# Hybrid attention / DeltaNet block on eight cores: the opening, the gates, the own products and the last period rearranged

**Profiler page.** One profiled execution on the slowest core, in us unless ns is written; L12 is line 12 of the kernel. 1 busy time (PEld: TensorE's weight loads), 2 busy tenths in 40 slices (PEclk: granted clock), 3 DMA queues, 4 the chain that ended last, 5 costly groups with the idle time before them and its releaser, 6 DMA issues.

```text
span 1267.6 us, 16285 instructions; the slowest of 8 cores (1255.7 to 1267.6 us)
## 1 busy us (share of the span) xinstructions
PE 1142.0 (90%) x5952; PEld 952.0 (75%) x5952; DVE 772.1 (61%) x1968; ACT 504.1 (40%) x887; POOL 409.6 (32%) x320
## 2 busy tenths in 40 slices
PE   5376678599999999999999999999999999999795
PEld 3354457487888788888888888888888888887673
DVE  3898976944854486448644771378136813681676
ACT  6666553132523242324333432343233323332654
POOL 1212222421345134512441254115511451144334
PEclk9798889789999999999999999999999999999898
DMA  8989804333155314531453133113411341139474
GB/s 270 317 272 300 293 9 125 95 99 92 43 149 142 99 43 114 169 101 42 112 163 116 43 103 106 49 43 100 109 44 40 98 118 36 48 92 241 139 256 137
DMA packets 61041, 157.48 MB, mean 124 GB/s; under 512 B 7305, under 2 KB 7305, under 8 KB 55457
## 3 DMA queue, kind: packets, MB, share of 16 engines
q1 hardware_dynamic: 60962, 156.44, 40.9%
HBM read 155.30 MB, written 1.12 MB: 123 GB/s over the span
## 4 chain that ended last, share of the span: by engine, by line
PE 74%; DVE 14%; DMA 5%; ACT 4%; issue 2%; POOL 0%; SPq 0%; ACTq 0%; DVEq 0%; POOLq 0%
PE ps L654 49%; PE ps L702 5%; DVE ada L1187 4%; PE ps L699 2%; DMA ada<-in_w_mod 2%; PE ps L850 2%; PE ps L756 2%; PE ps L742 2%; DMA own_raw<-in_w_own 2%; PE ps L828 1%; DVE small L1377 1%; PE ps L816 1%; PE ps L752 1%; ACT ada L900 1%; PE ps L771 1%
## 5 line engine op out<-in xcount | busy, mean ns | idle before, releaser
L654 PE MATMUL ps<-h_hi,wr_hi 128*128 128x512 f32 x1008 | 341.0, 420 | 41.1 <-DVE h_lo L1200 30.2
L569 POOL TENSOR_TENSOR wr_lo<-w_raw,wr_hi 128x512 fp32r<-128x512 f32 x120 | 160.8, 1340 | 509.5 <-ACT wr_hi L916 509.5
L654 PE MATMUL ps<-h_lo,wr_hi 128*128 128x512 f32 x1008 | 317.8, 397 | 0.0
L654 PE MATMUL ps<-h_hi,wr_lo 128*128 128x512 f32 x1008 | 314.3, 393 | 0.0
L654 PEld LDWEIGHTS ps<-h_hi,wr_hi 128*128 128x128 f32 x1008 | 175.4, 192 | 75.8 <-issue 51.6
L574 POOL TENSOR_TENSOR own_lo<-own_raw,own_hi 128x512 fp32r<-128x512 f32 x128 | 166.9, 1316 | 182.4 <-ACT own_hi L924 181.9
L654 PEld LDWEIGHTS ps<-h_hi,wr_lo 128*128 128x128 f32 x1008 | 191.5, 190 | 44.1
L654 PEld LDWEIGHTS ps<-h_lo,wr_hi 128*128 128x128 f32 x1008 | 191.8, 190 | 42.7
L924 ACT ACTIVATE own_hi<-own_raw 128x512 fp32r<-128x512 f32 x128 | 80.2, 630 | 197.1 <-DMA own_raw<-in_w_own 194.2
L1021 ACT ACTIVATE small<-ps 128x128 f32<-128x128 f32 x64 | 17.7, 277 | 250.9 <-PE ps L771 250.9
L916 ACT ACTIVATE wr_hi<-w_raw 128x512 fp32r<-128x512 f32 x120 | 74.9, 625 | 70.4 <-DMA w_raw<-in_w_main 70.3
(11 more groups left out here) (242 smaller groups left out, 1858.6 us busy)
## 6 DMA issues: line engine op xcount, KB each, us to landing
ada<-in_w_mod SPq DMA_DIRECT2D x32, 1024.0 KB, 14.7
own_raw<-in_w_own SPq DMA_DIRECT2D x128, 256.0 KB, 4.0
w_raw<-in_w_main SPq DMA_DIRECT2D x126, 256.0 KB, 2.7
mixed<-in_w_gate SPq DMA_DIRECT2D x64, 256.0 KB, 3.3
wo_raw<-in_w_out SPq DMA_DIRECT2D x32, 512.0 KB, 9.4
x_rows<-in_x_all SPq DMA_DIRECT2D x8, 1024.0 KB, 17.1
rows_bc<-rows_scratch SPq DMA_DIRECT2D x16, 512.0 KB, 5.8
own_raw<-in_w_main SPq DMA_DIRECT2D x6, 256.0 KB, 10.2
```

What stands on the lines that cost most here:

```text
L569: pool.tensor_tensor(wr_lo[:, i % W_RING, :, :], w_raw[:, i % W_RING, :, :], wr_hi[:, i % W_RING, :, :].bitcast(F32), ALU.subtract).then_i ...
L654: mm = pe.matmul(half(to, g), w, half(h[:, kt, :], g), start=(kt == 0 and n == 0), stop=(kt == KT - 1 and n == 2))
```

**Starting point.**

| what | value |
|---|---|
| median of 3 runs | 1268.13 us (1267.12 to 1273.0) |
| the profiled execution | 1269.31 us, span 1267.6 us on the slowest core |
| PE, DVE, ACT, POOL busy, share of span | 90%, 61%, 40%, 32% |
| begin | the last PE step of it ends at about 168 us |
| bytes moved in 0 to 170 us | 46.05 MB; 335 GB/s in the stretch 50 to 80 us |
| PE busy in 330 to 1150 us | 815.03 of 820 us, granted clock 1.00 |
| PE busy in 240 to 250 us, 250 to 260 us | 0.04 us at clock 0.59, 10.00 us at clock 0.50 |
| PE busy in 1180 to 1190 us | 5.95 us at clock 0.69 |
| last PE step of the output product ends | about 1256.4 us |

**Computes.**

```python
mod = silu(c) @ w_ada + b_ada                  # w_ada: 2048 x 6144
shift, scale, gate = split(mod, 3)
h = rmsnorm(x, norm_g) * (1 + scale) + shift   # x: 1024 x 2048
p = h @ w_in                                   # q, k, v, z of FoX and of DeltaNet, 8 heads of 128 each,
                                               # and three gate columns a head: f, a, b
F = cumsum(log_sigmoid(f + b_fgate))                           # bias of the attention
g = -exp(A_log) * softplus(a + dt_bias); beta = sigmoid(b)     # decay and strength of DeltaNet
fox_o = softmax(rms(q) @ rms(k).T * scale + F_i - F_j) @ v     # times silu(z)
gdn_o = chunked gated delta rule on silu(conv4(q, k, v))       # normalised, times silu(z)
x = x + gate * (concat(fox_o, gdn_o) @ w_out)
out = rmsnorm(x, final_g)
```

**Change tried.**

1. Begin: the scaling of x on VectorE is gone. ScalarE writes a diagonal matrix of the rows' reciprocal norms, and TensorE multiplies x by it, which scales and turns at once. Blocks of x and modulation tiles are loaded alternately, and VectorE multiplies modulation tile n right after it has copied block n. The last k-step of h is handled in two halves.
2. Gates: the 24 gate columns are turned first, so that the pointwise work runs on 128 partitions by 192 columns instead of 96 by 1024; the running sums are products with a triangle of ones on TensorE instead of scans. The delta steps of period 0 start at slot 12 instead of 16, and those behind the solve are spread over slots 28 to 40.
3. Own products: `h_hi` and `h_lo` lie in one tensor, and one matmul of 264 columns replaces two of 132; the two halves are added on ScalarE and VectorE afterwards.
4. Last period and tail: output weights are split from slot 23 on instead of 30, and the last gain is applied on VectorE instead of GpSimd.

```diff
-            for tb in range(NB):
-                sp.dma_start(x_rows[:, tb, :], x_all[tb]).then_inc(rows_loaded[tb], 16)
+            load_x(0)
             for n in range(2 * KT):
-                if n == 4:
-                    sp.wait_ge(x_squared, NB)
+                if n + 1 < NB:
+                    load_x(n + 1)
...
-                        mm = pe.transpose(turned_x(tb, half_kt)[:, k, :], blk(x_rows[:, tb, :], half_kt * KT // 2 + k),
-                                          ident[:, :])
+                        mm = pe.matmul(turned_x(tb, half_kt)[:, k, :], blk(x_rows[:, tb, :], half_kt * KT // 2 + k),
+                                       diag[:, tb % 2, :], start=True, stop=True)
...
-            for tb in range(NB):
-                scale_x(tb)
-                if tb:
-                    take_x(tb - 1)
-            take_x(NB - 1)
...
+            for n in range(2 * KT):
+                if n < NB:
+                    take_x(n)
+                mod_tile(n)
+                if n % 2 == 1:
+                    mod_cols(n // 2)
+                if NB < n < 2 * KT - 2 and n % 3 != 2:
+                    split_h((n - NB - 1) // 3 * 2 + n % 3)
+            split_h(KT - 2)
...
-                for j in range(NB):
-                    g = blk(g_u[32:32 + H, :], j)
-                    step(dve.tensor_tensor_scan(g, ones[32:32 + H, 0:1].to_broadcast([H, P]), g, 0.0,
-                                                ALU.mult, ALU.add))
...
+                    if m == 0 and slot == GATES_SUM:
+                        pe.wait_ge(dve_consts, 8)
+                        pe.wait_ge(gates_dve, 2 + 6 + 2)
+                        pe.matmul(mD[:, 0:H * NB], upto[:, :], gate_log[:, :, 32:32 + H], start=True, stop=True)
+                        for j in range(NB):
+                            mm = pe.matmul(blk(mAB, j)[0:32 + H, :], gate_log[:, j, 0:32 + H], upto[:, :],
+                                           start=True, stop=True)
+                        mm.then_inc(gates_turned, 1)
...
-            return {16: (0, 1, 2, 3), 18: (17, 4, 5, 6), 19: range(7, 15), 25: (15,), 26: (18, 19), 27: (20, 21),
-                    28: (22, 23)}.get(slot, (slot - 5,) if slot > 28 else ())
+            return {12: (0, 1, 2, 3), 13: (17, 4, 5, 6), 14: range(7, 15), 23: (15,), 28: (18,), 29: (19,), 30: (20,),
+                    31: (21,), 32: (22, 23), 33: (24,), 34: (25, 26), 35: (27,), 36: (28, 29), 37: (30,),
+                    38: (31, 32), 39: (33,), 40: (34, 35)}.get(slot, (slot - 5,) if slot > 40 else ())
...
-                for n, (w, h) in enumerate(((hi, h_hi), (hi, h_lo), (lo, h_hi))):
-                    pe.matmul(to[:, 0:P + HALO], w[:, 0:P], h[:, kt, OWN0 - HALO:SEQ], start=(kt == 0 and n == 0),
-                              stop=(kt == KT - 1 and n == 2))
+                own_q = lo_hi[:, :, kt * SEQ + OWN0 - HALO:(kt + 1) * SEQ]
+                pe.matmul(to[:, 0:2 * (P + HALO)], hi[:, 0:P], own_q, start=(kt == 0), stop=False)
+                pe.matmul(to[:, P + HALO:2 * (P + HALO)], lo[:, 0:P], h_hi[:, kt, OWN0 - HALO:SEQ], start=False,
+                          stop=(kt == KT - 1))
...
+        WO_FIRST_LOADS = (19, 21, 23, 25, 27, 28, 29, 30)
+        WO_FIRST_SPLITS = (23, 25, 26, 27, 28, 30, 31, 32)
...
-            for ch in range(0, CHUNKS, 2):
-                dve.wait_ge(y_gained, ch + 1)
-                dve.tensor_scalar(half(y_scaled, ch), half(y_scaled, ch), yrstd, None, ALU.mult).then_inc(y_done_dve, 1)
+            for ch in range(2, CHUNKS):
+                dve.scalar_tensor_tensor(out=half(y_scaled, ch), in0=half(y[:, :], ch), scalar=yrstd,
+                                         in1=half(fg_all[:, :], ch), op0=ALU.mult, op1=ALU.mult).then_inc(y_done_dve, 1)
```

More of the change, by code:

```diff
@@ L111, in hybrid_block @@
         x_ss, x_ln, x_rstd = (sb(n, [P, NB], F32, begin) for n in ("x_ss", "x_ln", "x_rstd"))
+        diag = sb("diag", [P, 2, P], F32, begin)
         begin.close()
-        x_junk, c_row = ada[:, 4, :], ada[0:1, 5, :]
+        x_junk, c_row = xT[:, :, SEQ - P:SEQ], ada[0:1, 5, :]
         main = ExitStack()
[L116 to L121, removed]
+        H_END, W_END = KT * SEQ, KT * SEQ + W_RING * HALF
+        lo_hi = sb("lo_hi", [P, 2, W_END + OWN_RING * HALF], F32R, main)
+        h_lo, h_hi = (lo_hi[:, i, 0:H_END].rearrange("p (k s) -> p k s", k=KT) for i in range(2))
+        wr_lo, wr_hi = (lo_hi[:, i, H_END:W_END].rearrange("p (a b c) -> p a b c", a=W_RING, b=4) for i in range(2))
+        own_lo, own_hi = (lo_hi[:, i, W_END:].rearrange("p (a b) -> p a b", a=OWN_RING) for i in range(2))
         key_or_t = [sb("key_or_t0", [P, SEQ], F32, main), sb("key_or_t1", [P, SEQ], F32, main)]
@@ L372, in hybrid_block, with wo_loads, wo_splits @@
                   [(k, hf) for hf in range(2) for k in LAST]
+        WO_FIRST_LOADS = (19, 21, 23, 25, 27, 28, 29, 30)
+        WO_FIRST_SPLITS = (23, 25, 26, 27, 28, 30, 31, 32)
+        def wo_loads(slot):
+            if slot >= 33:
+                return (slot - 25,) if slot - 25 < 2 * KT else ()
+            return (WO_FIRST_LOADS.index(slot),) if slot in WO_FIRST_LOADS else ()
+        def wo_splits(slot):
+            if slot >= 37:
+                return (slot - 29,) if slot - 29 < 2 * KT else ()
+            return (WO_FIRST_SPLITS.index(slot),) if slot in WO_FIRST_SPLITS else ()
         def wo_lo_place(q):
@@ L486, in chain_loads @@
             def chain_loads(m, slot):
-                if m == 0 and slot == 15:
-                    sp.wait_ge(gates_dve, GATES_ROWS)
+                if m == 0 and slot == GATES_STORE:
+                    sp.wait_ge(gates_dve, GATES_DVE)
+                    sp.wait_ge(gates_act, GATES_ACT)
                     sp.dma_start(rows_dram[1], g_u[0:H, :]).then_inc(rows_stored, 16)
@@ L520, in _ @@
                     if m == H - 1:
-                        if 19 <= slot < 27:
-                            load_wo(slot - 19)
-                        if slot == 34:
+                        for q in wo_loads(slot):
+                            load_wo(q)
+                        if slot == 39:
                             sp.wait_ge(own_used, KT * H)
                             sp.dma_start(y[:, :], x_own).then_inc(x_again, 16)
+                        if slot == 45:
                             sp.wait_ge(gate_stored, 16 * CHUNKS)
-                            sp.dma_start(gate_all[:, :], gate_dram.to_broadcast([P, D])).then_inc(gate_in, 16)
+                            sp.dma_start(gate_all[:, :], gate_dram.to_broadcast([P, D])).then_inc(gate_all_in, 16)
+                        if slot == 51:
                             sp.dma_start(fg_all[:, :], final_g.to_broadcast([P, D])).then_inc(final_g_in, 16)
-                        if slot >= 33 and slot - 33 + 8 < 2 * KT:
-                            load_wo(slot - 33 + 8)
                     chain_loads(m, slot)
-            for ch in range(CHUNKS):
-                sp.wait_ge((y_done_dve, y_done_act)[ch % 2], ch // 2 + 1)
+            for ch in (0, 2, 1, 3):
+                sp.wait_ge((y_done_act, y_done_dve)[ch // 2], ch % 2 + 1)
                 sp.dma_start(out[:, ch * HALF:(ch + 1) * HALF], half(y_scaled, ch)).then_inc(y_stored, 16)
@@ L604, in _ @@
                         pool.memset(g_u[:, :], 0.0).then_inc(u_zero, 1)
-                    if m == H - 1 and 0 <= slot - 30 < 2 * KT and wo_lo_place(slot - 30)[0] is wo_lo_pool:
-                        split_wo(slot - 30)
+                    if m == H - 1:
+                        for q in wo_splits(slot):
+                            if wo_lo_place(q)[0] is wo_lo_pool:
+                                split_wo(q)
                     if slot == 31:
@@ L788, in fox @@
             def fox(m, slot):
-                if slot == 28:
+                if slot == 28 + k_late(m):
                     pe.wait_ge(fox_sq, m + 1)
@@ L867, in _ @@
                         own_step(m, slot - 17)
-                    if m == 0 and slot == GATES_SLOT:
+                    if m == 0 and slot == GATES_TURN:
                         pe.wait_ge(consts, CONSTS)
-                        pe.wait_ge(gates_dve, GATES_ROWS)
+                        pe.wait_ge(gates_act, 1)
                         for j in range(NB):
-                            mm = pe.transpose(blk(mAB, j)[:, 0:96], blk(g_u[0:96, :], j), ident[0:96, 0:96])
+                            mm = pe.transpose(gate_in[:, j * GATES:(j + 1) * GATES], blk(g_u[0:GATES, :], j),
+                                              ident[0:GATES, 0:GATES])
+                        mm.then_inc(gates_turned, 1)
[6 more added lines that the diff above has]
+                                           start=True, stop=True)
                         mm.then_inc(gates_turned, 1)
@@ L944, in _ @@
                     act.wait_ge(h_affine, NB * (kt + 1))
+                    act.activation(h_hi[:, kt, :], xT[:, kt, :], ACT.Copy).then_inc(h_hi_done, 1)
                 else:
```

(82 more changed lines are left out.)

158 lines of the change are left out of this document (80 added, 78 removed).

**After the run.** The kernel now needs 0.86% less time.

| | before | after |
|---|---|---|
| median of 10 runs | 1267.62 us | 1256.89 us |
| ratio, 95% interval | | 0.9914, 0.9891 to 0.9938 |
| profiled execution, span of its slowest core | 1269.31, 1267.6 us | 1253.71, 1252.0 us |

What follows compares the result with a forecast made beforehand. The prediction gave each of four touched stages its own limit. Gains of 17, 17, 8 and 5 us sum to 47 us, of which 43 were kept: 1225 us, range 1208 to 1243 us.

Steps and rivals of the forecast that it cites:

- Begin: Start of the kernel: eight modulation tiles done while x arrives, then the transfer limits; end near 151 us, 17 us gained.
- 137 us and 8.5 behind the last tile: Start of the kernel: 46 MB at 335 GB/s takes 137 us, plus 8.5 us from last tile to last product.
- Gates and period 0: First period: delta steps start about 15 us earlier; nearly all TensorE waits and the slow stretch go, 17 us gained.
- 5 us for the slow clock behind the long wait: First period: after waiting for the inverse, TensorE works 10 us at clock 0.50, costing 5 us; nearly all goes.
- Own products: 128 steps with TensorE busy throughout: two matmuls, one of 264 columns, take 0.22 us instead of 0.28; 8 us gained.
- Last period and tail: End of the kernel: earlier splits remove part of the gaps around 1185 us, tail loses one hop; 5 us gained.
- The allowance of 4 us: Whole kernel: of the 47 us sum only 43 us kept, as a freed wait tends to uncover another.
- The way to a slower kernel: Begin and gates: x held to about 50 us, transfer late, TensorE stands at earlier slots; about 1276 us, slower chance 0.03.

**Why the prediction was right in its direction and wrong in its size.**

The kernel went from 1267.6 to 1256.9 us, 10.7 us faster. **The main cause is the merged own products:** with the one matmul of 264 columns split again into two of 132, and all else left changed, the kernel took 1266.3 us, so this part alone carries 9.4 us. All the other parts together made the kernel faster by only 0.2% (ratio 0.9984, interval 0.9973 to 0.9996): what period 0 gained besides, some 4 us by the medians of the cores, is set off by 0.6 us lost in each of periods 1 to 3 and by a last period that, with the matmul split again, was not shorter than before (180.8 against 178.1 us). The forecast was 1225 us, 43 us faster. Of its four terms the begin and period 0 were far too large, and the one for the last period is not borne out.

**Begin: 17 us forecast, 1.4 measured on the slowest core and 0.0 by the medians of the cores. This step failed.** The prediction let VectorE do eight modulation tiles while x arrives and then took the transfer, 46 MB at 335 GB/s, as the next limit. Its terms, 137 us and 8.5 behind the last tile, make 145.5 us; it said 151 without a reason for the rest. The last tile did land at about 144 us, some 10 us earlier than before. But VectorE finished with that tile only at 155.0 us, and from there to the last product it took 11.8 us instead of 8.5. The overlap is what the prediction had wrong, as VectorE's work is not free to move:
- x, eight tiles and the first weight group are 17.6 MB. At 335 GB/s that is 53 us, from a start at 3 us, and VectorE could indeed take up the seventh tile only at 57.3 us. Alternating the loads gives tiles early and x late. The last block of x was copied at 63.1 us instead of 45.1. VectorE waited 24 us for blocks of x, 17 of them for the first, and ended the eighth tile at 67.0 us. The old kernel, which starts its tiles only after x, had ended the seventh at 67.9 us, with two splits of h besides: the same point.
- From 68 us on the same 84 us of VectorE work are left as before. With the last 24 tiles cut to half their columns, the key tile's first copy came at 157.5 instead of 164.2 us: VectorE's work sets this stretch, though only 6.6 of the some 26 us taken from it came through. With the two late weight groups left out, which took a 13.2 us wait from ScalarE and 6.2 us from VectorE, it came at 163.2; 5.3 of the 6.2 us were lost again to GpSimd's work beside VectorE's and to a later block of x.
- Scaling on TensorE takes 10.3 us from VectorE but adds 0.40 us a block to ScalarE, which paces the blocks where the loads do not (with x loaded and copied first, every 3.57 us; before, 3.36), and 16 products take 3.84 us where 16 transposes took 1.97 at the same full clock. With transposes put back the begin ended only 0.4 us earlier, which is within the scatter (164.2 to 165.7 us in three executions with the same begin). With the alternation undone it ended 3.4 us later; so the alternation earns about 3 us and the rest of the begin's change costs 2 to 3, by subtraction.
- Near the end, the split of the second-to-last k-step is put behind the last tile. Both last k-steps of TensorE then start at 156.8 us and take 10.0 us in one piece, at a mean clock of 0.83. VectorE finished the begin 4.3 us earlier than before (159.4 against 163.7), the key copy only 1.4. That this order loses the other 3 us is read from the trace, not tried.

**Gates and period 0: 17 us forecast, 1.8 measured on the slowest core and 5.3 by the medians of the cores, with some 1.4 us of the own products in both. This step failed too.** The prediction took it that a gates' chain shorter by 15 us removes nearly all of the 12.4 us wait for the inverse, the 3.0 us wait for the keys and the slow clock behind them. The chain was reckoned roughly right: the row sums were done at 183.3 instead of 198.0 us. On the slowest core the trace shows three things that took the gain; none was tried alone. The rows then needed 9.2 us through memory instead of 6.1, so the delta steps started 11.7 us earlier, not 15. VectorE's chain from there to the inverse took 2 us longer, and the inverse came at 240.4 instead of 250.0 us; but TensorE, no longer held 8.6 us by GpSimd's splits, reached it at 234.1 instead of 237.5 us, so that only 6.1 of the 12.4 us of wait went. And the steps packed closer opened new waits: 6.4 instead of 3.0 us for the normalised keys, and 6.6 us for the steps behind the inverse. In all TensorE's idle time fell by 4.8 us in this period, and its busy time rose by 3.1 us (119.6 to 122.7), although its own products were shorter: 2.9 us are new products of the gates. By the medians of the cores the idle time fell by 5.8 us and the busy time stayed (122.2 and 122.4).

The prediction also counted 5 us for the slow clock behind the long wait. The clock fell all the same: 10.0 us at 0.51 from 250 us on, as before at 0.50. With 15 rounds of the solve left out, the wait for the inverse was gone and period 0 took 6.4 us less: 3.4 us of idle time, as the wait for the next step grew from 2.0 to 4.6 us, and 3.0 us of busy time, as the clock fell only to 0.74 and 0.75 over 20 us. That the slow stretch hangs on the wait is borne out in part; the change had left half of the wait, and with it the slow stretch.

**Own products: 8 us forecast, 9.4 measured.** The mechanism was right. The step went from 0.28 to 0.19 us (0.22 forecast), and TensorE is busy throughout those periods, so all of it reaches the end: with the matmul split again, each of the periods 1 to 6 took 1.4 us longer on every core. Against the kernel before, periods 1 to 3 show only 0.8 us of it by the medians; some other part of the change costs 0.6 us in each. The later adding of the two halves on ScalarE and VectorE may be it, but this was not tried.

**Last period and tail: 5 us forecast, 5.1 measured on the slowest core, but not borne out.** About 1.4 us of it belong to the own products. By the medians of the eight cores the stage took 178.1 us before and 176.6 after, and in the five other executions that leave both it and the own products as changed, 178.4 to 179.8. That the slowest core hit the forecast is luck. From TensorE's last product to the end it takes 10.9 us instead of 11.2. This part was not tried alone.

The allowance of 4 us for freed waits that uncover others was the right thought and far too small. The way to a slower kernel that the prediction named came true in part: x came later even than its 50 us, and TensorE stood 6.4 us for the keys at the earlier slot; but the transfer did not end as late as before, and neither stage got longer.

**What to carry to other kernels.**

Before work is moved into an engine's idle time, write down when its data arrives there: if both orders need the same bytes, the work ends at much the same time (here the order was worth about 3 us, not 19), and only what is left behind the last arrival counts. A shortened chain is worth the smaller of what it shortens and what its waiter then lacks, so follow the waiter too, as other waits ahead of it may vanish with the same change. Stages are best compared on all cores: the slowest core showed 1.8 us for period 0 and 5.1 for the last one, where the medians of the cores showed 5.3 and 1.4. The term that came true was the one on the engine that was busy throughout, 0.09 us in each of 128 steps.

**What the runs showed of the hardware.**

- VectorE and GpSimd held each other up. Three GpSimd subtractions took 3.72 us while VectorE stood idle and 7.21 us beside its work. A VectorE instruction over 2048 columns took 2.29 us, and 3.38 and 3.36 us beside a GpSimd subtraction of SBUF operands; a VectorE subtraction over 1024 columns took 2.31 instead of 1.22 us. By the Trainium skill, page "SBUF — State Buffer", section "Who interferes with whom", the two share one port pair under an exclusive lock, for which a VectorE operation with two SBUF inputs contends with a GpSimd operation that reads SBUF. The trace agrees: 1.1 us more on each of three instructions in a row.
- Sixteen fp32 products of 128x128 by a diagonal took 3.84 us at full clock, twice the 1.97 us of sixteen transposes, and the trace has two records for each. The Trainium skill, page "TensorE: Matmul & The Clock Gate", section "Terms", calls the transpose mode four times faster for FP32. Here, with loads of the stationary operand between, it is a factor of 1.95, and the measurement decides.
- One matmul of 264 columns and one of 132 took 0.19 us where three of 132 took 0.28: 0.09 us less for the same 396 columns, with one matmul and one load of the stationary operand fewer. Over the 128 steps it was worth 9.4 us of the kernel.
